# A pair of blocks through one expert's gate-up weights, and a first block ahead of the tables

### What is the reference?

```python
mod = c_act @ w_ada[l] + b_ada[l]
sh1, sc1, gt1, sh2, sc2, gt2 = [m[:, None, :] for m in jnp.split(mod, 6, axis=-1)]
h = rms_norm(x, g_norm1[l]) * (1.0 + sc1) + sh1
...
logits = (h @ w_router + b_router).astype(jnp.float32)
top_v, top_e = lax.top_k(logits, TOP_K)
gate = jax.nn.softmax(top_v, axis=-1)
...
gu = xblk @ w_gate_up[e] + b_gate_up[e]
g = jnp.minimum(gu[:, :D_FF], SWIGLU_LIMIT)
u = jnp.clip(gu[:, D_FF:], -SWIGLU_LIMIT, SWIGLU_LIMIT)
hid = g * jax.nn.sigmoid(SWIGLU_ALPHA * g) * (u + 1.0)
return hid @ w_down[e] + b_down[e]
```

### What was edited?

At places 12 and 23 the block count is at least 3, and the first two blocks go through each gate-up piece together: both blocks' rows are gathered and turned first (the second's into hidT), and each piece is used for bank 4 and then for bank 5. The third block and later ones go as before. Elsewhere a block's rows are gathered whole instead of in two halves. The first block of expert 0 starts when "starts" is done, and "tables" goes into it behind its second piece; SyncE loads the first two down pieces of expert 1 without the order. Some of the tables' neighbours on TensorE and VectorE move. At the start, the bias of the modulation is loaded as columns instead of replicated rows, the sum of four row groups gives columns at once (no transposes after it), and the last w_ada load is split in two.

```diff
-GMAX = 64
+GMAX = 72
+JOINT = 12
...
     def refill(e, s):
-        sp.wait_ge(ev("order_ready"), 1)
+        if s == 0:
+            sp.wait_ge(ev("slots_ready"), 1)
         last = last_pieces(sp, e)
         for place in sorted({(j + SLOTS) // PIECES for j in range(PIECES)}):
-            expert = expert_at(e + place)
+            if s == 0 and place == 1:
+                expert = 1
+            else:
+                if s == 0:
+                    sp.wait_ge(ev("order_ready"), 1)
+                expert = expert_at(e + place)
...
-            load_b_ada(act, 0, 4, cond_in)
+            act.dma_start(b_col, b_ada[0, 0:4 * COLS].rearrange("(m p) -> p m", p=P)).then_inc(cond_in, 16)
...
+                link(dve.tensor_scalar(fewest[:, 0:1], col_of, float(JOINT), 3.0, ALU.is_equal, ALU.mult))
+                link(dve.tensor_scalar(fewest[:, 1:2], col_of, float(JOINT + TURN), 3.0, ALU.is_equal, ALU.mult))
+                dve.tensor_scalar(nbT, nbT, fewest[:, 0:1], fewest[:, 1:2], ALU.max, ALU.max)
...
+            def first_pair(g):
+                choose(g + 1, slot_next, next_block(g)).then_inc(ev("next_ready"), 1)
+                dve.wait_ge(ev("next_ready"), g + 1)
+                dve.wait_ge(ev("xg_done"), g + 1)
+                gather_map(g + 1, slot_next).then_inc(ev("sel_ready"), 1)
+                dve.tensor_scalar(onehot_b[0:3 * QR, :], iota_q[0:3 * QR, :], 0.0,
+                                  block_hot[0:3 * QR, bass.ds(g + 1, 1)], ALU.mult, ALU.add).then_inc(ev("hot_ready"), 1)
+                dve.wait_ge(ev("xg_done"), g + 2)
+                dve.transpose(hidT, chunk_cols(banks[6][:, 0:HW])).then_inc(ev("xT_ready"), 1)
+                choose(g + 2, slot_next, next_block(g + 1)).then_inc(ev("next_ready"), 1)
+                dve.wait_ge(ev("next_ready"), g + 2)
+                gather_map(g + 2, slot_next).then_inc(ev("sel_ready"), 1)
+                dve.wait_ge(ev("gu_used"), g * KC + 2 * KC)
+
+                def third_rows():
+                    dve.wait_ge(ev("xg_done"), g + 3)
+                    dve.transpose(xT, chunk_cols(banks[6][:, 0:HW])).then_inc(ev("xT_ready"), 1)
+                    bias_map(g + 2).then_inc(ev("hot_ready"), 1)
+                hidden(banks[4], g, 0, third_rows)
+                dve.wait_ge(ev("hid_ready"), g + 1)
+                hidden(banks[5], g + 1, 1, None)
...
-            start_acc(2)
+            start_acc(3).then_inc(ev("acc_set"), 1)
...
+            starts_of_experts()
...
+                if paired:
+                    pe.wait_ge(ev("sel_ready"), first + 2)
+                    gather()
+                    pe.wait_ge(ev("xT_ready"), first + 2)
+                    for k in range(KC):
+                        w = piece(k)
+                        if k == 4:
+                            pe.wait_ge(ev("hot_ready"), first + 2)
+                        gate_up_piece(w, k, xT, banks[4], onehot)
+                        gate_up_piece(w, k, hidT, banks[5], onehot_b)
+                    pe.wait_ge(ev("sel_ready"), first + 3)
+                    gather()
+                with pe.Fori(2 if paired else 0, blocks) as b:
...
-                        if k == 3:
-                            pe.wait_ge(ev("xT_rest"), g + 1)
+                        if s == 0 and k == 1:
+                            tables_by_place()
...
-                    gather_halves(first)
+                    gather()
...
+            expert(0, 0, 0)
+            expert(1, 1, 0)
             with pe.Fori(0, E // TURN) as p:
-                for s in range(TURN):
-                    expert(p * TURN + s, s, p)
+                for s in range(2, TURN + 2):
+                    expert(p * TURN + s, s, p, s == JOINT)
```

More of the change, by code:

```diff
@@ L47 @@
 BIG = 12582912.0
-EVENTS = ("acc_done", "acc_set", "ada_added", "ada_made", "angle_ready", "bias_part_ready", "bias_rest_ready",
+EVENTS = ("acc_done", "acc_set", "ada_made", "angle_ready", "bias_part_ready", "bias_rest_ready",
           "c_act_ready", "keys_ready", "places_ready", "columns_ready", "comb_done", "consts", "counters", "mul2_ready", "x2_half",
@@ L54 @@
           "g_turned", "gu_used", "h2_ready", "heads_ready", "hT_upper", "hid_ready", "hidT_ready", "hot_ready", "hT_parts",
-          "mask_ready", "merged_ready", "mod_col_ready", "mod_zeroed", "modT_done", "mT_parts", "negm_ready", "negtop_ready",
+          "mask_ready", "merged_ready", "mod_col_ready", "mod_zeroed", "mT_parts", "negm_ready", "negtop_ready",
           "next_ready", "now_ready", "order_ready", "out0_ready", "out1_ready", "p_norm", "part_out", "pool_steps", "prod_ready",
@@ L59 @@
           "u_ready", "u_turned", "v_gelu", "var_ready", "vec_steps", "vn_ready", "vp_ready", "w_lower_dve", "w_lower_half", "w_upper_half",
-          "w_upper_ready", "ws_masked", "x2_ready", "xg_done", "xg_rest", "xn_ready", "xT_ready", "xT_rest",
+          "w_upper_ready", "ws_masked", "x2_ready", "xg_done", "xn_ready", "xT_ready",
           "y_out", "y_ready", "yaT_parts", "ybT_parts")
@@ L222, in bass_hybrid_layer @@
         selg = by_tile(cut(TILES * BM))
-        onehot = cut(BM // 2).bitcast(BF16)
+        onehot, onehot_b = cut(BM // 2).bitcast(BF16), cut(BM // 2).bitcast(BF16)
         gT = cut(TILES * P)
@@ L242, in bass_hybrid_layer @@
         bonus, shift, key, rough, place = (cut(E + 2)[0:E, :] for _ in range(5))
+        fewest = cut(2)[0:E, :]
         larger = cut(E)[0:E, :]
@@ L269, in bass_hybrid_layer @@
         g1_col = col(KC)
+        b_col = mod[:, 0, 0:2 * KC]
         mod_col = col(2 * KC).rearrange("p (s k) -> p s k", s=2)
@@ L313, in bass_hybrid_layer @@
         mod_stored, gt1_in, sc2_in, sh2_in = (sem(n) for n in ("mod_stored", "gt1_in", "sc2_in", "sh2_in"))
-        pair_in = [sem(f"pair_in{i}") for i in range(4)]
+        pair_in = [sem(f"pair_in{i}") for i in range(5)]
         ring_in = [sem(f"ring_in{i}") for i in range(RING + 1)]
@@ L447, in _ @@
                     chunks = slice(4 * a, 4 * a + 4)
-                    sp.dma_start(pair[i][:, chunks, :],
-                                 w_ada[0, :, 2 * i * COLS:(2 * i + 2) * COLS].rearrange("(k p) n -> p k n", p=P)[:, chunks, :])\
-                      .then_inc(pair_in[2 * i + a], 16)
+                    for last, cols in enumerate([slice(0, 2 * COLS)] if (i, a) != (1, 1) else [slice(0, COLS), slice(COLS, 2 * COLS)]):
+                        sp.dma_start(pair[i][:, chunks, cols],
+                                     w_ada[0, :, 2 * i * COLS:(2 * i + 2) * COLS].rearrange("(k p) n -> p k n", p=P)[:, chunks, cols])\
+                          .then_inc(pair_in[2 * i + a + last], 16)
             def load(name, w, used=None):
@@ L553, in refill @@
                                 load_gate_up_pair(sp, expert, at, at % PIECES)
+            refill(0, 0)
             with sp.Fori(0, (E - 2) // TURN) as p:
-                for s in range(TURN):
+                for s in range(1, TURN + 1):
                     refill(p * TURN + s, s)
-            for s in range((E - 2) % TURN):
+            for s in range(1, (E - 2) % TURN):
                 refill((E - 2) // TURN * TURN + s, s)
@@ L923, in _ @@
                 dve.tensor_scalar(h2[:, t, :], x_sb[:, t, :], rstd[:, t:t + 1], None, ALU.mult).then_inc(ev("xn_ready"), 1)
-            dve.wait_ge(cond_in, 16 * 5)
+            dve.wait_ge(v0_half_in, 16)
+            dve.wait_ge(ev("ada_made"), 4)
+            upper(w_upper[0][:, 0:4, :], ring[0][:, 0:4, :]).then_inc(ev("w_upper_half"), 1)
+            dve.wait_ge(cond_in, 16 * 2)
             dve.wait_ge(ev("rows_made"), 4)
[L927 to L933, removed]
+            link(dve.tensor_tensor(mod_col.rearrange("p s k -> p (s k)"),
+                                   banks[6][:, 0:8 * NQT].rearrange("p (m n) -> p m n", n=2)[:, :, 0], b_col, ALU.add))
             dve.scalar_tensor_tensor(mul1, mod_col[:, 1, :], 1.0, g1_col, ALU.add, ALU.mult)\
@@ L1291, in _ @@
             last.then_inc(ev("gates_ready"), 1)
+            dve.wait_ge(ev("route_consts"), 4)
+            dve.tensor_scalar(onehot[0:3 * QR, :], iota_q[0:3 * QR, :], 0.0, quarter_ident[0:3 * QR, 0:1], ALU.mult, ALU.add)
+            dve.memset(onehot[3 * QR:P, :], 0.0).then_inc(ev("hot_ready"), 1)
             dve.wait_ge(ev("xg_done"), 1)
-            for half, event in enumerate(("xT_ready", "xT_rest")):
-                w = slice(half * P, (half + 1) * P)
-                dve.transpose(xT[:, w], chunk_cols(banks[6][:, w])).then_inc(ev(event), 1)
+            dve.transpose(xT, chunk_cols(banks[6][:, 0:HW])).then_inc(ev("xT_ready"), 1)
             row_of, col_of = place[:, 0:E], place[:, E:E + 1]
@@ L1316, in _ @@
             places()
+            dve.wait_ge(ev("places_ready"), 1)
             column_to_row(0, numbers[:, 0:1])
@@ L1332, in _ @@
             dve.wait_ge(ev("columns_ready"), 1)
-            dve.memset(onehot[3 * QR:P, :], 0.0)
-            bias_map(0).then_inc(ev("hot_ready"), 1)
             bank = z_wait(dve, "tables")
```

(95 more changed lines are left out.)

### What did one profiled run look like?

How to read it: one execution, slowest core, us unless ns; L and a number is a source line. 1 busy time by engine, 2 the same in 40 slices (tenths; PEclk the granted TensorE clock), 3 DMA queues, 4 the chain that set the end, 5 groups by cost and what they waited for, 6 DMA issues and landing times.

```text
span 1231.0 us, 29330 instructions
## 1 busy us (share of the span) xinstructions
PE 996.9 (81%) x11481; PEld 513.8 (42%) x11482; DVE 470.9 (38%) x1247; ACT 165.3 (13%) x286; POOL 15.0 (1%) x50
## 2 busy tenths in 40 slices
PE   3899999987866998767779989868677799876775
PEld 1667777863421443322324534314223244332322
DVE  1886877985321333312223323313112133321222
ACT  2221133042110101001011011101000010100101
POOL 0100000000000000000000000000000000000000
PEclk9899999997997999978899999979889799987987
DMA  9986777988999999999999699999999999999996
GB/s 345 377 308 236 269 260 263 339 315 345 423 424 427 427 418 425 426 425 425 422 426 396 249 424 426 424 426 425 425 426 424 426 425 405 425 424 425 424 425 267
DMA packets 73058, 474.49 MB, mean 385 GB/s; under 512 B 7529, under 2 KB 9513, under 8 KB 39053
## 3 DMA queue, kind: packets, MB, share of 16 engines
q1 hardware_dynamic: 69904, 469.39, 93.1%
q10 hardware_dynamic: 2588, 3.03, 0.9%
q0 software_dynamic: 480, 0.83, 0.3%
HBM read 472.17 MB, written 1.06 MB: 384 GB/s over the span
## 4 chain that ended last, share of the span: by engine, by line
PE 44%; DMA 37%; DVE 8%; SPq 6%; issue 4%; ACT 1%; DVEq 0%; ACTq 0%
PE bank L1886 17%; DMA gate_up<-in_w_gate_up_dram 17%; DMA down<-in_w_gate_up_dram 14%; PE acc L1495 11%; PE bank L1918 9%; SPq L407 3%; DMA gate_up<-in_w_ada_dram 3%; DMA gate_up<-in_w_down_dram 3%; SPq L419 2%; PE acc L1832 2%; DVE front L1388 1%; PE bank L1517 1%; DVE mod L1417 1%; DVE gate_up_r L859 1%; DVE mod L1390 1%
## 5 line engine op out<-in xcount | busy, mean ns | idle before, releaser
L1886 PE MATMUL bank<-gate_up,mod 128*32 128x512 f32 x2288 | 302.2, 658 | 96.3 <-DMA gate_up<-in_w_gate_up_dram 75.7
L1886 PEld LDWEIGHTS bank<-gate_up,mod 128*32 128x32 f32 x2288 | 73.4, 116 | 273.3 <-issue 183.6
L1387 DVE STREAM_TRANSPOSE front<-bank 128x256 f32<-128x256 f32 x50 | 22.5, 450 | 386.6 <-PE bank L1886 386.6
L1918 PE MATMUL bank<-gate_up,mod 128*32 128x256 f32 x2336 | 137.9, 382 | 30.1 <-DVE mod L1408 18.7
L1495 PE MATMUL acc<-gate_up_r 128*128 128x512 f32 (+1 forms) x544 | 134.1, 392 | 5.0 <-DVE gate_up_r L859 3.1
L831 ACT ACTIVATE front<-front 128x256 f32<-128x256 f32 x50 | 20.8, 416 | 828.3 <-DVE front L1392 828.3
L1886 PE MATMUL bank<-down,mod 128*32 128x512 f32 x672 | 89.5, 652 | 29.5 <-DMA down<-in_w_gate_up_dram 26.5
L1495 PEld LDWEIGHTS acc<-gate_up_r 128*128 128x128 f32 x544 | 99.4, 190 | 31.8 <-issue 6.0
L1918 PEld LDWEIGHTS bank<-gate_up,mod 128*32 128x32 f32 x2336 | 72.7, 110 | 89.7 <-issue 23.8
L375 DVE TENSOR_TENSOR gate_up_r<-gate_up,gate_up_r 128x4096 fp32r<-128x4096 f32 (+1 forms) x18 | 73.2, 4069 | 0.6
L1417 DVE TENSOR_TENSOR mod<-bank,mod 128x256 f32<-128x256 f32 x50 | 21.2, 425 | 133.7 <-PE bank L1918 133.7
(11 more groups left out here) (306 smaller groups left out, 748.1 us busy)
## 6 DMA issues: line engine op xcount, KB each, us to landing
gate_up<-in_w_gate_up_dram SPq DMA_DIRECT2D x87, 2048.0 KB, 39.0
gate_up<-in_w_down_dram SPq DMA_DIRECT2D x96, 1024.0 KB, 34.1
down<-in_w_gate_up_dram SPq DMA_DIRECT2D x21, 2048.0 KB, 35.7
gate_up<-in_w_ada_dram SPq DMA_DIRECT2D x12, 2048.0 KB, 13.3
x_room<-in_w_gate_up_dram SPq DMA_DIRECT2D x12, 2048.0 KB, 37.4
down<-in_w_down_dram SPq DMA_DIRECT2D x22, 1024.0 KB, 35.8
gate_up<-in_w_in_dram SPq DMA_DIRECT2D x9, 2048.0 KB, 9.6
gate_up<-in_w_gate_up_dram SPq DMA_DIRECT2D x12, 1024.0 KB, 8.8
```

Of the source, the lines that this page charges most:

```text
L1886: last = pe.matmul(banks[4][q * BM:(q + 1) * BM, :], xT[:, k * BM:(k + 1) * BM], w.rearrange("p a (i q n) -> p q a i n", q=NG, n=2 * BM)[: ...
L1918: last = pe.matmul(banks[7][q * BM:(q + 1) * BM, 0:HW], hidT[:, k * BM:(k + 1) * BM], in_groups(w[:, k % 2, :])[:, q], start=(k == 0), sto ...
```

### How long did it take before?

| what | us |
|---|---|
| median of three runs (1231.88 to 1235.29) | 1235.02 |
| the profiled execution, its own time | 1233.12 |
| span of its profile | 1231.0 |
| TensorE busy | 996.9 (81%) |
| VectorE busy | 470.9 (38%) |
| DMA, mean over the span | 385 GB/s, 474.49 MB |

### Did it help?

The edit saved 0.72% of the run time.

With the change the kernel takes 1223.22 us (median of 5 runs, 1222.5 to 1225.14) beside 1231.88 us for the kernel before, run next to it. The ratio is 0.9928, with a 95% interval of 0.9912 to 0.9944, or 8.9 us off. The profiled execution's span went from 1231.0 to 1220.7 us.

What follows compares the result with a forecast made beforehand. The prediction took the expert weights' DMA at about 425 GB/s to bound the kernel from 300 us on. Its terms were 1235 - 6 (place 12) - 1 (place 23) - 3 (around 300 us) = 1225 us, range 1217 to 1232.

Steps and rivals of the forecast that it cites:

- The bound: From 300 us on, expert weights bound the kernel at about 425 GB/s; DMA time without a free slot returns at the end.
- The pairs: At place 12, 3.6 or 6.8 us behind the last arrival instead of 11.9, taken as 6 us off; place 23, about 1 us.
- a wait for the third block's rows: Behind the pair at place 12: a little more wait, allowed for in taking 6 us off.
- The first block ahead of the tables: Around 300 us the DMA loses 1.7 + 2.4 us; not waiting for the tables and loading two downs early gives 3 us back.
- The hole at place 23: At place 23 the DMA's hole is about 1 us, and it closes.
- The start: At the start, 1,536 more small packets cost 2 us (6.6 us at the queue's mean), about what the shorter modulation chain returns.
- Gathering a block's rows whole: Behind multi-block places, gathering whole rows at once instead of halves costs some tenths of a microsecond, hidden elsewhere.

### Why was the prediction right, and what it missed?

The forecast was 1225 us with a range of 1217 to 1232, and 1223.22 us were measured. It started from 1235 us, and the kernel before took 1231.88 us beside the change, so the gains are what can be compared: 10 us forecast, 8.9 measured. The main cause of the gain is the pair, the first two blocks of the largest expert's place (place 12) going through each gate-up piece together. At that place the DMA runs dry because slots come free only in its last block and behind it (SyncE's refills waited up to 28.6 us there for TensorE's gate-up matmuls before, and 25.7 us for its downs); with the second block riding on the first's wait for weights, that moment comes about 8 us sooner. Taking the pairs out of the changed kernel, and nothing else, brought the time back to 1232.45 us beside 1232.54 us for the kernel before, and the time that the DMA loses from 640 to 720 us rose from 9.4 to 17.5 us.

Point by point:

- The bound. The forecast said that from 300 us on the DMA at 425 GB/s sets the end, and that a hole in it comes back in full. In all four experiments the time moved with the hole that was opened or closed, within a microsecond: 8.3 us of time for 8.1 us of hole (pairs out), 2.8 for 2.6 (first block behind the tables), 2.6 for 1.7 (TensorE's loop written out), 7.6 for 7.6 (pairs out of the written-out code). Putting the first block back behind the tables reopened the early hole and left the late one at 9.3 us, so what is gained early isn't given back.
- The pairs, forecast at 6 us for place 12 and 1 us for place 23. Both together were worth 8.3 us when they alone were taken out, and 7.6 us with TensorE's loop written out; by the intervals such a difference is good to some 2.5 us. The mechanism was right: with the loop written out, the last two pieces, each for both blocks, took 3.64 us behind the last arrival, where 3.6 was forecast. The 6 us look a little small. The forecast had worked out 8.3 us on TensorE and taken two off for a wait for the third block's rows, which is 1.45 us in the trace (628.54 to 629.99) where the step between blocks took 1.14 us before.
- The jump, which the forecast did not have. This is the step that failed. The diff made TensorE's loop over places run from 2 to 12 instead of 0 to 10, so that one copy of the code serves places 12 and 23. The jump back, in front of place 11 before, now stands behind place 12. In both traces TensorE stands still there. Before, TensorE still waited for weights at place 12 afterwards (3.06 and 2.66 us), and the DMA moved 426 and 424 GB/s from 600 to 640 us, so nothing seems lost by it, but no run wrote out the loop of the kernel before. Writing the loop out in the changed kernel removed the gap and took the time from 1223.22 to 1220.99 us, with intervals that overlap; without pairs, where intervals are apart, it was worth 3.2 us.
- The first block ahead of the tables, forecast at 3 us: 2.8 us by the run that put it back, 2.6 us by the DMA's hole in it. The forecast read 1.7 + 2.4 us for this hole off the DMA's busy share; by GB/s, as the other holes were read, it was 4.5 us.
- The hole at place 23, the smaller sister of place 12. It was 1.2 us from 1000 to 1040 us and is gone with the change, but it was 0.1 us too when the pairs were taken out, and 0.9 us when the loop was written out besides. So whether the pair closed it isn't shown.
- The start, forecast at nothing: more small packets against a shorter chain. Both are smaller than forecast. The modulation columns came half a microsecond earlier (the step that uses them starts at 35.84 us instead of 36.32), and between 10 and 30 us the DMA moved 386 and 378 GB/s instead of 398 and 405, about 1 us lost. No run took the new start out alone.
- Gathering a block's rows whole, forecast as some tenths and hidden but for places of several blocks: the later blocks of place 12 are 8.73 us apart with the change, before 8.47. They stand in front of the hole, so there it isn't hidden. No run priced it alone.

By the runs the sum is 8.3 + 2.8 - 2.6 = 8.5 us of the 8.9 measured, where the forecast had 6 + 1 + 3; this counts the jump's former place as free. A pair term that was, if anything, too small and a jump that was missing cancel in part, and that is luck.

The jump's gap before, on TensorE (start, length, and the idle time before it), and the DMA behind it (windows as above):

```profile
590.98 1.91 PE L1918 MATMUL bank<-x_room,mod 128*32 128x256 f32 x32
599.93 7.42 PE L1886 MATMUL bank<-gate_up,mod 128*32 128x512 f32 x40 [7.04 <-issue]
...
600.00:620.00 20.00, 18.42 (x220) 7.19 (x224) 4.30 (x15) 1.70 (x2) 0.00 (x0) 0.85 1.02 426
620.00:640.00 20.00, 14.19 (x152) 4.92 (x148) 3.75 (x15) 1.70 (x2) 0.00 (x0) 0.91 1.01 424
```

### What carries over to other kernels?

Where a ring of buffers feeds an engine, look at the moment in which the largest item gives its slots back: work that can be done while its own data arrive should not stand behind the last arrival. And when a change turns a loop, look at where its jump back comes to stand: put it in front of a wait that is there anyway, not behind the stretch that holds the slots. A gap on an engine is worth what the bounding resource loses by it: here some 3 us for a gap of 8 behind the largest expert's blocks, and no sign of a loss for a gap of 7 one place ahead of them, where the DMA went on at 425 GB/s.

### What did the runs show of the hardware?

A jump back over a long loop body on TensorE cost 7.04 us in the kernel before, 8.09 us with the change, 8.26 us with the first block put back behind the tables and 7.48 us with the pairs taken out; 0.53 and 0.38 us of idle time were left in the two kernels whose code went straight on. The loop over the blocks of a place jumps back too, over far fewer instructions: between two blocks of place 12 TensorE was idle for 0.57 us, which the profile puts down to VectorE. Behind the 8.09 us the granted clock was at the lower of its two levels, 1.2 GHz, for 688 to 692 us (0.50), and 40 matmuls took 6.37 us instead of 4.50. The DMA queues of 680 to 694 us, after (packets, MB, share), show instruction packets among the weights in that stretch:

```profile
q1 hardware_dynamic: 427, 4.18, 77.5%
q8 instruction: 2, 0.03, 0.9%
q14 instruction: 1, 0.01, 0.1%
```

That TensorE waited for them, behind weights in the same engines, is only a guess: no run measured it, and the profile's page counts nearly as many such packets for the written-out loop (63) as for the jump (65).

The Trainium skill, "Advanced Engine Details and Errata", Control Flow Timing, puts a branch at about 51 ns and a compare with a branch at about 108 ns. The gaps here are 65 to 76 times the latter, so for this jump the measurement decides. The Trainium skill, "Advanced Engine Details and Errata", ISA Cache, has code kept in lines of 16 KB, 256 instructions each, 128 KB on TensorE. The trace's instruction packets agree with the size of a line (1.06 MB in 65 packets, 16 KB each). A turn of eleven places has at least 11 x 256 = 2,816 TensorE instructions (64 matmuls and 64 weight loads in each of its gate-up and down rows). By the Trainium skill's figures under that title these are an estimated 180 KB, more than is kept; no run here shows what is kept.
